# Storing routing scores in two halves with counters of their own, and reordering the transfers around them, in an eight-core hybrid decoder layer

### What does this kernel compute?

```python
xn = rms_norm(x, norm_mix_w)
q, k, v, u, gv = split(xn @ w_in)                 # 1024 -> 1792
attn = sink_attention(rope(rms_norm(q)), rope(rms_norm(k)), v, window=128)
gm   = gelu(u) * (tril(w_spatial) @ rms_norm(gelu(gv)) + b_spatial)
h = x + concat(rms_norm(attn), rms_norm(gm)) @ w_out
# PEER: 128*128 experts of one neuron, 8 product-key heads, top 16
xn = rms_norm(h, norm_ffn_w)
s = einsum('nhpc,hpkc->nhpk', (xn @ w_query).reshape(n, 8, 2, 128), sub_keys)
s_top, i_top = top_k(s, 16)
best, idx = top_k(all pair sums of s_top, 16);  expert = i1 * 128 + i2
act = gelu(expert_u[expert] . xn)
y = h + sum(softmax(best) * act * expert_v[expert])
```

### What was edited?

Each item's score store becomes two, one for columns 0 to 1023 and one for 1024 to 2047, each issued when its two blocks are evicted, and each with its own counter; ScalarE waits for the half that it is about to overwrite. The store of xn2 is issued ahead of the first half's store and has one counter for each of its two buffers. The scores to be routed are loaded one period earlier. GpSimd's second conversion block waits for item 2 and for the cached keys and values; blocks 3 to 5 have no wait of their own any more (before, blocks 2 to 5 waited for their items, and block 4 for the cached keys).

```diff
--- before.py
+++ after.py
@@ -320,7 +320,7 @@
 
         s = Sems(nc, top, [f"{x}_cast{q}" for x in ("UTs", "Vs") for q in range(4)] + [f"{x}_ld{i}" for x in ("U", "V") for i in range(NRP)] + [f"S_ld{i}" for i in range(4)] + [f"XT_ld{i}" for i in range(4)] + [
             "consts0", "consts", "early", "win0", "win1", "win2", "win3", "wout", "in_ld0", "in_ld1", "in_ld2", "in_ld3", "y_st0", "y_st1",
-            "wq0", "wq1", "wq2", "wq3", "skT", "wc_ps", "wc_outA", "wc_outD", "R_ps", "R_out", "S_st", "XT_st",
+            "wq0", "wq1", "wq2", "wq3", "skT", "wc_ps", "wc_outA", "wc_outD", "R_ps", "R_out", "SA_st", "SB_st", "XT_st0", "XT_st1",
             "nkp_st", "ks_st", "kv_all", "ngv_st", "kvnew", "pn", "pn_ex", "pt0",
             "setup_d", "setup_a", "x_sq", "x_rms", "fd", "xn", "xnT_ps", "xnT", "kv_ps", "q_ps", "u_ps", "gv_ps",
             "kv_out", "q_out", "u_out", "gv_out", "qk_ss", "qk_rms", "qk_used", "qks", "vaug", "qkT_ps", "qkT_out",
@@ -356,12 +356,13 @@
             def store_xn2(i):
                 Pn, m = rows(i), sub_of(i)
                 sp.wait_ge(s["XT"], body_items(i))
-                sp.dma_start(out=XTs[m, :, :, 0:Pn], in_=XTo[i % 2][:, :, 0:Pn]).then_inc(s["XT_st"], 16)
-
-            def store_scores(i):
+                sp.dma_start(out=XTs[m, :, :, 0:Pn], in_=XTo[i % 2][:, :, 0:Pn]).then_inc(s[f"XT_st{i % 2}"], 16)
+
+            def store_scores(i, half):
                 Pn, m = rows(i), sub_of(i)
-                sp.wait_ge(s["R_out"], 4 * body_items(i))
-                sp.dma_start(out=Ss[128 * m:128 * m + Pn, :], in_=Sst[0:Pn, :]).then_inc(s["S_st"], 16)
+                cols = slice(half * 1024, half * 1024 + 1024)
+                sp.wait_ge(s["R_out"], 4 * (i - 1) + 2 * half + 2)
+                sp.dma_start(out=Ss[128 * m:128 * m + Pn, cols], in_=Sst[0:Pn, cols]).then_inc(s["SB_st" if half else "SA_st"], 16)
 
             def load_scores(p, u):
                 m, b = ORDER[p], score_buffer(p, u)
@@ -431,7 +432,8 @@
                     sp.wait_ge(s["qks"], each(LAST))
                     sp.dma_start(out=nk_p, in_=kf[:, :]).then_inc(s["nkp_st"], 16)
                     sp.dma_start(out=nv_p, in_=vf[:, :]).then_inc(s["nkp_st"], 16)
-                    sp.wait_ge(s["XT_st"], 16 * (LAST - 2))
+                    sp.wait_ge(s["XT_st0"], 16 * ((LAST - 2) // 2))
+                    sp.wait_ge(s["XT_st1"], 16 * ((LAST - 1) // 2))
                     load_u(0)
                     load_xt(0)
                     sp.dma_start(out=XTr[:, :, 496:512], in_=XTs[SMP, :, :, 0:NS]).then_inc(s["XS_ld"], 16)
@@ -448,20 +450,20 @@
                     load_v(2)
                     sp.dma_start(out=hb[0:NS, :], in_=y_s).then_inc(s["hb_ld"], 16)
                 if 1 <= t - 4:
-                    store_scores(t - 4)
-                if t == SPOS + 2:
+                    store_scores(t - 4, 1)
+                if i <= LAST:
+                    store_xn2(i)
+                if t == SPOS + 1:
                     sp.wait_ge(s["attn"], 2 * body_items(SPOS))
                     sp.dma_start(out=iotai[:, :], in_=iotai_d).then_inc(s["iotai"], 16)
                     sp.dma_start(out=codes[:, :], in_=codes_d).then_inc(s["iotai"], 16)
-                    sp.wait_ge(s["S_st"], 16 * (t - 4))
+                if t in (SPOS + 1, 8, 10, 13):
+                    sp.wait_ge(s["SA_st"], 16 * (t - 4))
+                    sp.wait_ge(s["SB_st"], 16 * (t - 4))
                     for u in range(4):
-                        load_scores(0, u)
-                if t in (9, 11, 14):
-                    sp.wait_ge(s["S_st"], 16 * (t - 4))
-                    for u in range(4):
-                        load_scores({9: 1, 11: 2, 14: 3}[t], u)
+                        load_scores({SPOS + 1: 0, 8: 1, 10: 2, 13: 3}[t], u)
                 if i <= LAST:
-                    store_xn2(i)
+                    store_scores(i, 0)
 
             for n in range(LAST_STEP):
                 w = window_of(n)
@@ -471,8 +473,10 @@
                 if n >= 2 * NRP and n % 2 == 1:
                     load_v(n // 2)
                 if k == 0 and w == 0:
-                    sp.wait_ge(s["S_st"], 16 * (NT + 1))
-                    sp.wait_ge(s["XT_st"], 16 * (NT + 1))
+                    sp.wait_ge(s["SA_st"], 16 * LAST)
+                    sp.wait_ge(s["SB_st"], 16 * LAST)
+                    sp.wait_ge(s["XT_st0"], 16 * (LAST // 2))
+                    sp.wait_ge(s["XT_st1"], 16 * ((LAST + 1) // 2))
                 if k in (0, 2) and w == 0:
                     load_scores(POS[3], k // 2)
                 if k in (9, 13) and w + 3 < NSUB:
@@ -525,11 +529,11 @@
             for q in range(4):
                 pool.dma_start(out=wqT[q][:, :, :], in_=wqT_d[:, q * 4:(q + 1) * 4, :]).then_inc(s[f"wq{q}"], 16)
             for i in range(1, NT + 1):
-                if 2 <= i < 6:
+                if i == 2:
                     pool.wait_ge(s["xn"], each(i))
                 elif i >= 6:
                     pool.wait_ge(s["xn"], each(i - 2))
-                if i == 4:
+                if i == 2:
                     pool.wait_ge(s["kv_all"], 32)
                 for k in (2 * i - 2, 2 * i - 1):
                     pool.dma_start(out=UTs[k * 2:(k + 1) * 2, :, 0:2048].rearrange("c p x -> p c x"), in_=UT_d[k * 2:(k + 1) * 2].rearrange("c p x -> p c x")).then_inc(s[f"UTs_cast{k // 8}"], 16)
@@ -916,8 +920,8 @@
 
             def scores_out(i, us):
                 Pn = rows(i)
-                if us[0] == 0 and i >= 2:
-                    act.wait_ge(s["S_st"], 16 * (i - 1))
+                if i >= 2:
+                    act.wait_ge(s["SA_st" if us[0] == 0 else "SB_st"], 16 * (i - 1))
                 for u in us:
                     act.wait_ge(s["R_ps"], 4 * (i - 1) + u + 1)
                     act.copy(out=Sst[0:Pn, u * 512:(u + 1) * 512], in_=O[u % 2][0:Pn, :]).then_inc(s["R_out"], 1)
@@ -996,8 +1000,10 @@
                     for k in range(4):
                         yield
                     if w == 1:
-                        act.wait_ge(s["S_st"], 16 * (NT + 1))
-                        act.wait_ge(s["XT_st"], 16 * (NT + 1))
+                        act.wait_ge(s["SA_st"], 16 * LAST)
+                        act.wait_ge(s["SB_st"], 16 * LAST)
+                        act.wait_ge(s["XT_st0"], 16 * (LAST // 2))
+                        act.wait_ge(s["XT_st1"], 16 * ((LAST + 1) // 2))
                         act.wait_ge(s["y_st0"], 16 * (NT // 2))
                         act.wait_ge(s["y_st1"], 16 * (NT // 2 + 1))
                     if w + 1 >= 4:
@@ -1283,7 +1289,7 @@
                 Pn = rows(i)
                 v.wait_ge(s["xn2T_ps"], body_items(i))
                 if i >= 3:
-                    v.wait_ge(s["XT_st"], 16 * (i - 1))
+                    v.wait_ge(s[f"XT_st{i % 2}"], 16 * ((i - 1) // 2))
                     v.wait_ge(s["R_ps"], 4 * (i - 2))
                 v.tensor_tensor(out=XTo[i % 2][:, :, 0:Pn], in0=T1[:, :].rearrange("p (c t) -> p c t", c=8)[:, :, 0:Pn],
                                 in1=nwffn[:, :].unsqueeze(2).to_broadcast([128, 8, Pn]), op=ALU.mult).then_inc(s["XT"], 1)
```

### Where does the old version spend its time?

The page is one execution under the profiler, slowest core; times in us unless marked ns, Lnnn a source line. Parts: engine busy times, 40 slices in busy tenths (PEclk is TensorE's granted clock), DMA queues, the critical chain, the costliest instruction groups (busy, mean ns, idle before and its releaser), DMA issues.

```text
span 2936.2 us, 50353 instructions; the slowest of 8 cores (2913.9 to 2936.2 us)
## 1 busy us (share of the span) xinstructions
PE 2441.4 (83%) x15144; PEld 1319.3 (45%) x15144; DVE 1645.4 (56%) x4918; ACT 920.1 (31%) x1907; POOL 409.8 (14%) x103
## 2 busy tenths in 40 slices
PE   3716444542686999999999999999999999999998
PEld 1403212221343565555555555555555555555543
DVE  4615557664775777566675575765756654331111
ACT  3514224331453333233233332322323323221111
POOL 2010031230200221120220202202102020000000
PEclk8658776776888999999999999999999999999999
DMA  9999999999935886666576676666666666657778
GB/s 179 125 141 142 135 143 138 142 149 135 154 94 193 265 280 207 217 207 216 195 234 210 207 232 201 216 210 203 216 217 204 208 200 205 205 194 216 221 226 272
DMA packets 192512, 569.24 MB, mean 194 GB/s; under 512 B 48352, under 2 KB 53632, under 8 KB 189648
## 3 DMA queue, kind: packets, MB, share of 16 engines
q1 hardware_dynamic: 168816, 488.42, 52.6%
q0 software_dynamic: 23440, 77.60, 22.4%
HBM read 605.25 MB, written 107.48 MB: 243 GB/s over the span
## 4 chain that ended last, share of the span: by engine, by line
PE 68%; DMA 17%; DVE 7%; issue 4%; another core or an unknown queue 2%; ACT 2%; SPq 1%; DVEq 0%; POOL 0%; ACTq 0%; POOLq 0%
PE p_T L783 29%; PE p_O L811 11%; DMA Ss<-s_Sst 10%; PE p_M L811 9%; PE p_T L811 5%; PE p_F L811 4%; PE p_F L738 4%; PE p_O L626 3%; DMA s_UTb<-UTs 2%; DMA s_Sb<-Ss 1%; DMA s_win_b<-win 1%; DMA XTs<-s_XTo 1%; PE p_M L800 1%; PE p_F L559 1%
## 5 line engine op out<-in xcount | busy, mean ns | idle before, releaser
L783 PE MATMUL p_T<-s_XTr,s_UTb 128*128 128x384 bf16 (+3 forms) x6144 | 1023.4, 310 | 18.1 <-DMA s_UTb<-UTs 15.3
L1041 ACT ACTIVATE s_HT<-p_T 128x384 bf16<-128x384 f32 (+3 forms) x768 | 350.8, 457 | 1417.4 <-PE p_T L783 1417.4
L783 PEld LDWEIGHTS p_T<-s_XTr,s_UTb 128*128 128x128 bf16 x6144 | 582.9, 98 | 444.4 <-issue 33.7
L1470 DVE TENSOR_TENSOR s_HT<-s_HT,s_WT 128x128 bf16<-128x128 bf16 (+2 forms) x1024 | 273.5, 288 | 708.9 <-ACT s_HT L1041 708.3
L517 POOL TENSOR_TENSOR s_Ge<-s_iotaf,s_Gd 128x128 f32<-128x128 f32 (+1 forms) x17 | 353.2, 20778 | 1488.2 <-DVE s_Gd L1385 1488.2
L811 PE MATMUL p_O<-s_Vb,s_HT 128*128 128x512 bf16 x1536 | 459.5, 381 | 3.3 <-DVE s_hb L1435 3.3
L811 PE MATMUL p_M<-s_Vb,s_HT 128*128 128x512 bf16 x1280 | 416.8, 379 | 2.5 <-DVE s_hb L1435 2.5
L971 ACT CAST s_WT<-p_F 128x512 bf16<-128x512 f32 x512 | 295.9, 581 | 19.6 <-PE p_F L738 19.1
L811 PE MATMUL p_F<-s_Vb,s_HT 128*128 128x512 bf16 x640 | 242.5, 379 | 2.7 <-DVE s_hb L1435 2.7
L811 PE MATMUL p_T<-s_Vb,s_HT 128*128 128x512 bf16 x640 | 242.6, 379 | 0.0
L738 PE MATMUL p_F<-s_Ab,s_Bb 128*128 128x128 bf16 x2064 | 199.4, 221 | 16.7 <-ACT s_WT L971 9.7
(11 more groups left out here) (187 smaller groups left out, 1968.6 us busy)
## 6 DMA issues: line engine op xcount, KB each, us to landing
s_UTb<-UTs SPq DMA_DIRECT2D x384, 512.0 KB, 5.1
s_Vb<-Vs SPq DMA_DIRECT2D x384, 512.0 KB, 3.8
UTs<-UT POOLq DMA_DIRECT2D x32, 1024.0 KB, 135.6
Vs<-Vv POOLq DMA_DIRECT2D x32, 1024.0 KB, 145.2
Ss<-s_Sst SPq DMA_DIRECT2D x16, 1024.0 KB, 24.2
s_Sb<-Ss SPq DMA_DIRECT2D x64, 256.0 KB, 5.2
s_xt<-xp SPq DMA_DIRECT2D x17, 512.0 KB, 14.4
y_p<-s_ht SPq DMA_DIRECT2D x16, 512.0 KB, 25.8
```

The lines of the kernel that those rows point to most:

```text
L783: mm = pe.matmul(A[:, c0:c1], lhsT=UTb[q % NRP][:, n % 2, dc * 128:(dc + 1) * 128], rhs=XTr[:, dc, base + c0:base + c1], start=(dc == 0), ...
L1041: act.activation(out=HT[n % 3][:, c0:c1], in_=A[:, c0:c1], func=AF.Gelu).then_inc(s["gelu"], 1)
L1470: last = v.tensor_tensor(out=hv, in0=hv, in1=WT[:, s0:s1, n % NCH, :], op=ALU.mult)
```

### How fast was the old version?

| | |
|---|---|
| median of three runs | 2932.31 us (2928.61 to 3303.03) |
| profiled execution | 2937.75 us, span of its slowest core 2936.2 us |
| busy share of the span | PE 83%, DVE 56%, ACT 31%, POOL 14% |
| first expert products on the chain of waits | about 925 us |
| share of the 16 DMA engines, first 1150 us | conversions and weights (software queue) 57.1%, all else 32.4% |
| from 450 to 550 us | PE busy 50.19 us, DVE 75.78 us, ACT 44.13 us, DMA share 1.01 |
| from 1000 to 1100 us | PE busy 97.81 us, DMA share 0.88 |
| score store `Ss<-s_Sst`, issue to landing | 24.2 us (median of 16) |

### What was predicted before the run?

TensorE fills the back, so only an earlier start gains, and DMA engines are full until 805 us. Of 74 us idle DMA time at the front's end, 62 were taken: 2932 - 62 = 2870 us, range 2825 to 2925.

### Faster or slower?

New time over old: 0.9882, so faster.

The changed kernel took 2896.76 us in its profiled execution, against 2937.75 us before. Ratio to the kernel before: 0.9882, interval 0.9856 to 0.9908, so 1.2% or about 35 us faster. (Some executions of every kernel here are lengthened by a lower clock on some cores, 3090.44 us the longest of the change; they are left out of the comparisons, and with them the median of 2929.19 us.) The forecast was 62 us, so the direction is right and the size nearly twice too large.

A forecast was written before the change was run, and what follows sets the result against it.

The forecast's parts named there:

- What bounds the kernel: Back: TensorE is full and its work unchanged, so any gain is an earlier start, now at about 925 us.
- waits of some 230 us: Front: score-store, routing-score and cached-key waits, removed one by one; not all cashable, DMA engines being full until 805 us.
- the price of the bytes: Front's transfers: no byte is taken away; no higher engine time for the same bytes was counted against the 62 us.
- 62 of 74 us of idle time: End of the front: four 30 us stretches hold 74 us of idle DMA time, 62 us taken as gain.
- a short idling there: Front, around 150 to 200 us: DMA engines may idle briefly as the second block waits for cached keys; no size.
- Half stores off ScalarE's path: Front: each half has most of a period to land before its columns are needed, addressing ScalarE's 92.8 us wait.
- The forecast's counter-case: Front: full DMA engines only redistribute waiting; some 25 us remain, 2907 us, within 2%, an outcome given 0.44.
- the waits for scores to route: Front: VectorE waited 89.5 us; asking for routing scores a period earlier addresses this.
- at the cached keys: Front: a 50.4 us wait with every compute engine still; two conversion blocks no longer stand ahead of the keys.

### Why the prediction had the right direction and nearly twice the size

**What bounds the kernel: right.** The forecast said that TensorE fills the back and that any gain is an earlier start of it. The back took 2011 us before and 2004 after, and began at 890.8 us instead of 925.2.

**Main cause of the outcome.** Engine time is here the time for which transfers keep the core's 16 DMA engines busy, as if all 16 worked at once. Up to the start of the back, float32-to-bfloat16 conversions and weights take 657 us of it, before and after, and nearly all of that stretch is filled. The change filled idle DMA time ahead of the back: 75 us were idle before, 25 after. Of the 50 us, 16 went into a higher price for the same 130.46 MB, and 34 became the gain. In the kernel before, the conversions were over at about 816 us and the last token tile's output store was issued at 892 us; in the changed kernel both came together, at 849 and 856 us. That conversion traffic bounds the front was shown directly: with half of it, the changed kernel's back began at 749 us and the kernel took 2761.92 us. The 289 us of engine time that this took away brought only 142 us, so another limit is not far behind.

**Which part brought it: either one, most of it.** With GpSimd's reordering of the conversion blocks alone, the kernel was 1.04% faster (30 us), with everything but that 0.77% (23 us), with both 1.18%. They do not add, as both use up one reserve of idle DMA time, which stood at 36, 40 and 25 us in the three. The forecast's argument that waits of some 230 us can't all be cashed in, since DMA engines are full until 805 us, was the sound step.

**The step that failed: the price of the bytes.** The forecast took 62 of 74 us of idle time as the gain, and so let the same bytes cost the same engine time as before. But SyncE's 52.21 MB took 193 us of engine time before and with GpSimd's part alone, and 209 to 211 us in the two kernels with halved stores, at 28736 packets instead of 26400. These 16 us are over half of the 28 us that the forecast was off. The 2336 additional packets are those of the halves: 2064 rows of scores go in two packets of 4 KB instead of one of 8 KB, and 17 more transfers add 272 small ones. Engine time rose in step with the packets: 0.117 us of one engine for each in all four kernels. With half of the conversions it was 0.107 with halves and 0.109 without, 192 against 179 us in all. So the price followed the number of packets and not the bytes; that the halves alone cost the 16 us is likely, but a run with halves alone was not made.

The remaining 12 us are idle time that was not filled: a DMA share of 0.70 from 100 to 150 us, where the second conversion block was held back for the cached keys (the forecast had named a short idling there, 50 us later), and 0.88 and 0.48 from 835 to 895 us. Kernels that filled these stretches did not start the back earlier: with the second conversion block released ahead of the cached keys again idle time fell to 13 us, with the back's first loads moved behind all stores of the last two items but the last half of their scores to 14 us, yet the backs began at 900 and 895 us, while engine time for the same bytes rose to 886 and 881 us (866 in the changed kernel). These ran on another chip than the changed kernel, so a difference of up to some 15 us isn't certain. Idle DMA time was thus an upper bound of what could be regained, and 62 of 74 was too near to it.

**Half stores off ScalarE's path: wrong.** The forecast gave each half most of a period to land, and so wrote off a wait of 92.8 us. It doubled to 185.4 us. A half store of 512 KB took 34.1 us to land, the whole of 1024 KB 24.2 us. Input loads went from 14.4 to 29.7 us and output stores from 25.8 to 41.8 us, with a new wait of 84.0 us at the input rows. This came with SyncE's part of the change (halves, order of its queue, earlier score loads): with GpSimd's part alone a whole store took 23.9 us, with everything but that a half took 33.5 us. Whether the halves do it, or that SyncE's transfers now stand closer behind one another, was not separated; the store of xn2, 256 KB as before, also went from 18.5 to 35.8 us.

The forecast's counter-case, waiting that is only redistributed with some 25 us left, was thus largely real, and the outcome of 34 us lies nearer to it than to 62. More than its 25 us came, as the waits for scores to route (89.5 to 15.4 us) and at the cached keys (50.4 us to none) did go away and items did run ahead. That 1.2% is within 2% had been given 0.44, faster by over 2% 0.50.

The Trainium skill, "DMA: Bandwidth & Descriptors", section on queues, rings and completion order, says that each engine takes turns between the queues that have work, one packet at a time. By that, smaller packets of stores move fewer bytes per turn against a conversion queue that always has work. The traces agree as far as they go: a half beats the whole with room (8.1 against 11.2 us, both with half of the conversions) and loses to it with the engines full. The packets themselves point to turns: in the changed kernel the conversion queue moved 2241 packets from 650 to 750 us and SyncE's queue 2242, though they differ in bytes (8.64 and 6.43 MB). "Perfetto Trace Analysis" of the Trainium skill, DMA Optimizations, ties the benefit of splitting transfers to engines that are generally idle; this front, at a share of 0.97 to 1.02 from 100 to 805 us before the change, is the opposite case.

**The hand-over: neither shown as the cause nor cleared.** Items (token tiles, 17 of them) were 75 us ahead at item 16 and the back only 34. Between them SyncE was held for 19.2 and 26.6 us at the issue of two loads for the back, and PE was busy 0.21 of 30 us. Moving these loads behind all stores of the last two items but the last half of their scores brought item 17 forward by 27 us (829 instead of 856, though items 15 and 16 came 17 us later there) and the start of the back not at all (895 us). But it moved the hold and did not remove it: the last half of the scores was ready at 863 us and its store was issued only at 881 us, behind the same loads. In each kernel that issued the two loads while conversions were moving, SyncE came free about when these ran out: at 846 us with the last conversions at 849 in the changed kernel, 845 and 846 with GpSimd's part alone, 857 and 857 with the second conversion block released early, 872 and 870 with the loads moved. Where no conversions were left, the same two issues took about 0.7 and 2.3 to 3.7 us. So part of the items' lead had been taken from the conversions, which were still being moved, and the queue held the last items back until they were done. What the start would be with the loads behind the very last store is open.

**Does full DMA cap the change's worth? No sign of it.** With conversion traffic halved in both kernels the change was worth 30 us again (2791.74 to 2761.92 us, one time each). With room there is little waiting to hide (32.2 us for score stores in the kernel before); without room there is much, but most of it is moved, not removed.

**Still open:** how much of the 23 us is the halves, the order of SyncE's queue, or the earlier score loads; how much of the 30 us is the early cached keys and how much the conversions released together; and why engine time for the same bytes and packets rises further (215 and 221 us for SyncE's 28736 packets) as the idle time is filled.

### What carries over to other kernels?

Where DMA engines are full, a latency wait can't be priced at its own length: take busy engine time up to the hand-over, before and after, and treat the idle part as a ceiling, not as the gain. Count the packets too, not only the bytes: splitting a store there costs engine time and can lengthen each piece's landing. Holding competing bulk transfers back behind one small urgent load brought as much (30 us for two changed lines, against 23 us for all the rest). When a lead built up early is gone at the end, ask both which other stream it was taken from and which queue stands until that stream is done. A run that moves a suspect has cleared it only if the trace shows it off the path.

### What did the runs show of the hardware that was not expected?

- The issue of a transfer can itself be held. Two loads of 256 KB and 32 KB on SyncE's queue took 19.2 and 26.6 us to issue beside the conversions, 13.5 and 3.4 us when issued 55 us later, shortly before these ended, and 0.66 and 3.66 us at a DMA share of 0.81 without conversions. Everything behind them in program order waits too.
- With both queues at work, the engines moved about as many packets of one as of the other: 404 and 400 from 820 to 835 us, with 1.56 and 0.34 MB. Without conversions SyncE's queue moved 3963 from 850 to 865 us.
- Engine time of equal bytes is not constant: 52.21 MB of SyncE's transfers took 193 us with whole score stores (26400 packets) and 209 to 221 us with halves (28736 packets).
- Half of a store landed later than the whole under full engines (34.1 against 24.2 us) and sooner with room (8.1 against 11.2 us).
